# Second mixer of a two-block layer stack: the last steps of each head's scan one place later among the linear products

**Profile.** One profiled execution on the slowest core, in us unless ns is written; L12 is line 12 of the kernel. 1 busy time (PEld: TensorE's weight loads), 2 busy tenths in 40 slices (PEclk: granted clock), 3 DMA queues, 4 the chain that ended last, 5 costly groups with the idle time before them and its releaser, 6 DMA issues.

```text
span 2115.4 us, 35679 instructions
## 1 busy us (share of the span) xinstructions
PE 1989.9 (94%) x15123; PEld 1591.5 (75%) x15123; DVE 1275.6 (60%) x2191; ACT 811.3 (38%) x1267; POOL 0.2 (0%) x4
## 2 busy tenths in 40 slices
PE   6998888899999999999999999999998799999998
PEld 5876555667788787788888888888887585887876
DVE  6623777555437565677777777777777734334433
ACT  4364333543224334534333343433434324332323
POOL 0000000000000000000000000000000000000000
PEclk9999889999999999999999999999999899999999
DMA  5330222325444332221211112121121032223221
GB/s 174 90 90 31 82 80 63 110 81 163 139 136 140 90 90 72 80 61 51 60 52 51 51 51 61 53 59 51 51 60 51 11 120 60 70 80 90 80 80 50
DMA packets 286160, 164.68 MB, mean 78 GB/s; under 512 B 6348, under 2 KB 283570, under 8 KB 286002
## 3 DMA queue, kind: packets, MB, share of 16 engines
q1 hardware_dynamic: 285492, 162.22, 26.0%
q10 hardware_dynamic: 510, 0.18, 0.0%
HBM read 160.29 MB, written 2.10 MB: 77 GB/s over the span
## 4 chain that ended last, share of the span: by engine, by line
PE 81%; DVE 10%; ACT 4%; issue 3%; DMA 1%; ACTq 0%; SPq 0%; DVEq 0%
PE bank L481 19%; PE bank L483 18%; PE bank L482 18%; PE bank L498 2%; PE bank L500 2%; PE bank L499 2%; PE bank L895 2%; PE bank L1035 1%; PE bank L943 1%; ACT wh L1106 1%; PE bank L926 1%; PE bank L464 1%; DMA stage<-in_w_up 1%; PE bank L903 1%; DVE wl L1621 1%
## 5 line engine op out<-in xcount | busy, mean ns | idle before, releaser
L1621 DVE TENSOR_TENSOR wl<-stage,wh 128x1024 fp32r<-128x1024 f32 (+1 forms) x246 | 298.5, 1215 | 500.1 <-ACT wh L1106 500.0
L481 PE MATMUL bank<-hh,wh 128*128 128x512 f32 x1384 | 564.8, 408 | 0.0
L1106 ACT ACTIVATE wh<-stage 128x1024 fp32r<-128x1024 f32 (+1 forms) x246 | 257.6, 1049 | 788.1 <-PE bank L483 482.5
L483 PE MATMUL bank<-hh,wl 128*128 128x512 f32 x1384 | 542.3, 392 | 0.0
L482 PE MATMUL bank<-hl,wh 128*128 128x512 f32 x1384 | 542.2, 392 | 0.0
L481 PEld LDWEIGHTS bank<-hh,wh 128*128 128x128 f32 x1384 | 260.9, 189 | 58.4 <-issue 6.4
L483 PEld LDWEIGHTS bank<-hh,wl 128*128 128x128 f32 x1384 | 260.8, 188 | 56.7
L482 PEld LDWEIGHTS bank<-hl,wh 128*128 128x128 f32 x1384 | 261.5, 189 | 48.2 <-issue 1.0
L481 PE MATMUL bank<-gh,wh 128*128 128x512 f32 x416 | 166.9, 401 | 16.7 <-DVE gl L1929 7.2
L482 PE MATMUL bank<-gl,wh 128*128 128x512 f32 x416 | 165.1, 397 | 0.0
L483 PE MATMUL bank<-gh,wl 128*128 128x512 f32 x416 | 165.0, 397 | 0.0
(11 more groups left out here) (379 smaller groups left out, 2691.5 us busy)
## 6 DMA issues: line engine op xcount, KB each, us to landing
stage<-in_hg_w_in SPq DMA_DIRECT2D x80, 512.0 KB, 3.6
stage<-in_ada_w SPq DMA_DIRECT2D x48, 512.0 KB, 3.9
stage<-in_w_up SPq DMA_DIRECT2D x44, 512.0 KB, 5.7
stage<-in_ft_w_in SPq DMA_DIRECT2D x32, 512.0 KB, 3.9
stage<-in_w_in SPq DMA_DIRECT2D x28, 512.0 KB, 3.8
stage<-in_w_down SPq DMA_DIRECT2D x16, 512.0 KB, 4.0
stage<-in_hg_w_out SPq DMA_DIRECT2D x16, 512.0 KB, 3.9
stage<-in_ft_w_out SPq DMA_DIRECT2D x16, 512.0 KB, 3.9
```

The lines of the kernel that those rows point to most:

```text
L481: pe.matmul(bank[t % NLIN][:], wh[:, s, k, :], xh[:, k, :], start=a, stop=False)
L483: mm = pe.matmul(bank[t % NLIN][:], wl[:, s, k, :], xh[:, k, :], start=False, stop=b)
L1106: do(A.activation(wh[:, l % NSPLIT, 0:nk, :], stage[:, u["slot"], 0:nk, :], ACT.Copy), "hi_ready")
L1621: do(X.tensor_tensor(wl[:, l % NSPLIT, 0:nk, :], stage[:, u["slot"], 0:nk, :], wh[:, l % NSPLIT, 0:nk, :].bitcast(F32), ALU.subtract), f"s ...
```

**Timings so far.**

| what | before |
|---|---|
| profiled execution, its own time | 2117.18 us |
| its span | 2115.4 us |
| mean granted TensorE clock | 0.975 |
| PE busy | 1989.9 us (94%) |
| VectorE busy / ScalarE busy | 1275.6 us (60%) / 811.3 us (38%) |
| chain that ended last, by engine | PE 81%, DVE 10%, ACT 4%, issue 3% |
| 1190 to 1440 us: PE busy, granted clock | 245.45 of 250 us, 1.00 |
| 1640 to 1680 us: PE busy, granted clock | 32.09 of 40 us, 0.84 |
| turn of the keys (L917) of two heads in succession | 1221.97 and 1271.63 us |
| from one linear product's start to the next's, chain of waits | 0.23 us |

**Task.**

```python
def hgrn_project(h, w_in, lb):
    p = (h @ w_in).reshape(B, N, HG_STREAMS, HG_HEADS, HG_HEAD_DIM)
    q = jax.nn.silu(p[0])
    f = lbh + (1.0 - lbh) * jax.nn.sigmoid(p[1:3])
    return q, 1.0 - f, jnp.log(f), p[3], p[4]

def step(S, inp):                       # one chunk of the recurrence
    qc, kc, vc, gc = inp
    b = jnp.cumsum(gc, axis=-2)
    decay = jnp.exp(jnp.where(causal, b[..., :, None, :] - b[..., None, :, :], -jnp.inf))
    scores = jnp.einsum('bhtc,bhtsc,bhsc->bhts', qc, decay, kc)
    o = scores @ vc + (qc * jnp.exp(b)) @ S
    S_new = exp(b_last) * S + (kc * jnp.exp(b_last - b))^T @ vc
    return S_new, o

def hgrn_readout(o, z, norm_g, w_out):
    y = rms_norm(o, norm_g) * jax.nn.silu(z)
    ...                                 # heads side by side, @ w_out
```

**Patch.** One more `yield` stands between `turn_keys` and `chunk_states`. The generator has 16 places where a head has 15. `chunk_states` and `inside` go from behind k = 1 of unit 4 to behind k = 5, and `output` from behind k = 5 to behind the unit's end. In the last head, both come one k later.

```diff
                 yield
                 turn_keys(g)
+                yield
                 yield
                 chunk_states(g)
                 inside(g)
                 yield
                 output(g)
                 yield
```

**After the run.** Faster: a run takes 1.1% less time than it did.

The changed kernel takes 2095.32 us (median of 6; 2091.43 to 2097.25) against 2118.82 us for the kernel before (median of 6; 2113.91 to 2122.8). The ratio is 0.9891, 95% interval 0.9875 to 0.9907: 1.1% faster. The forecast was 2104 us with a range of 2097 to 2112, so the direction was right and the size too small.

What follows compares the result with a forecast made beforehand. The prediction took TensorE to bound the stage, busy 245 of 250 us, so only its waits could change. Its terms summed to -14.3 us, giving 2104 us, range 2097 to 2112.

Steps and rivals of the forecast that it cites:

- The chain behind unit 4: Turn of the next values: output products behind unit 4 start VectorE's chain 1.8 us earlier, ending the usual 0.6 us wait: -8.7 us.
- The states' products: Products of the states: twelve more linear products ahead hide the 0.3 us wait for ScalarE's copy of turned keys: -4.7 us.
- The tail: After the last head's scan: its output comes one k later, with clock 0.84 and nothing to hide it: about +0.9 us.
- The last head: Last turn of the values, no unit 0 ahead: the 3.0 us wait for y_pre shrinks by 1.8 us.
- 0.9 us to spare for the state updates: Output's wait for the states: updates end 3.0 us behind their products' start, with 3.9 us of work before the output.

**Why the time fell, and why by more than forecast.**

**The main cause.** In what follows, unit 4 is the last group of 24 linear products of a head, k counts the eight steps of three products in a unit, and the mean-square product is TensorE's sum over the squared output. TensorE bounds the heads' stage, and it had two short waits in every head: one ahead of the products of the states, for ScalarE's copy of the turned keys, and one ahead of the turn of the next values, for VectorE's last step on the head before (y_pre, the output times silu of z). Moving the last steps one place later took away both: with the output alone moved the kernel was 13.8 us faster from the first head's scan to the end, with the states' products alone moved 8.4 us, with both 21.2 us. After the change TensorE is busy for 250.00 us of the 250 us between 1190 and 1440 us (245.45 us before), at a granted clock of 1.00 in both, and a head takes 48.29 us instead of 49.64 us.

**The chain behind unit 4: the mechanism right, the price too low.** The forecast said that 1.8 us of output products, once behind unit 4, let ScalarE's and VectorE's chain (high weights, sigmoid, low weights, silu, context, y_pre) start 1.8 us earlier against TensorE, more than the wait at the turn of the next values. It did: y_pre moved from 1.48 us behind the start of the mean-square product to 0.34 us ahead of it, by 1.82 us. The wait was priced by the profile's idle figure, about 0.6 us a head, 8.7 us in all. By the starts of the products it was 0.76 us (1.62 us from the mean-square product to the turn of the values, less 0.86 us without a wait), 10.6 us over 14 heads.

**The states' products: the term that was mis-sized most.** The forecast said that twelve more linear products ahead of them would hide the wait for the turned keys. That held, but it priced the wait at 0.3 us a head, 4.7 us in all, again from the idle figure. The products started 0.69 us behind the one ahead, where the step is 0.23 us, so 0.46 us was lost; and the stretch of the states' products itself fell from 1.44 to 1.33 us when it no longer waited in its middle for the second half of the keys. Together that is 0.57 us, 8.6 us over 15 heads. A kernel in which these products alone moved confirmed it with 8.4 us.

**The tail: too dear.** The forecast charged 0.9 us for the last head, whose output comes one k later. From its turn of keys the output did come 0.82 us later (4.41 to 5.23 us), but the first product that waits for the head's final result came only 0.11 us later (20.41 to 20.52 us): ScalarE squares the output after the high weights of the third unit, and that was the later of the two in both kernels. The whole stretch to the end grew by 0.4 us. Even that is not resolved: with the output alone moved, which comes one k later in the last head too, the stretch was 0.1 us shorter than before (448.36 us), and with the states' products alone moved, where the last head has the added place as well, 0.7 us longer (449.21 us).

**The last head: the amount right, the wait not.** The forecast took 1.8 us off the 3.0 us for which the last turn of the values waits for y_pre. The stretch between the last two turns of keys did fall by 2.23 us, of which 0.57 us are the states' products: 1.7 us are left. But the wait for y_pre stayed (3.05 us before, 3.29 us after). The one that fell is ahead of it, the mean-square product's wait for ScalarE's square of the output, from 2.18 to 0.69 us. With no further unit behind unit 4, the turn of the values starts 7.28 us after unit 4's last linear product in both kernels, and the output's 1.70 us now pass inside that time.

**The sum.** Fourteen heads gave 19.4 us (14 times 1.34, by which the usual head of 49.63 us got shorter, and 0.6 for two heads that had taken 0.3 and 0.4 us longer), the last one 2.2 us, the tail took back 0.4 us: 21.2 us where the terms of the forecast gave 14.3. Of these 6.9 us the states' products are 3.9, the turn of the next values about 2, the two long heads 0.6 and the tail 0.5. Between the medians lie 23.5 us. With 21.2 us the time would have been 2097.6 us, just inside the range that the forecast gave; the other 2.3 us are in no trace. They are no larger than the scatter of the 923 us ahead of the stage, which the change does not touch: 916.8 to 924.3 us.

**Where it was safe.** The gap between the states' products and the output shrinks from twelve linear products to six, and the forecast saw 0.9 us to spare for the state updates. Measured: the last update ends at 1221.77 us and the output starts at 1222.46 us, 0.7 us to spare; the products in between took 3.6 us and not 3.9 us. The fuller TensorE did not lose clock: it was busy for 675.00 instead of 661.94 us of the 675 us between 925 and 1600 us, at a granted clock of 1.00 in both kernels; over the whole kernel the clock is 0.974 against 0.975.

Most of the error, about 4.8 of the 6.9 us, has one root: waits of TensorE were summed from an idle time that starts where the trace shows a product to end. A linear product is shown with 0.40 us and followed by the next after 0.23 us, so 0.17 us of the wait ahead of the states' products is hidden in the duration; at the turn of the values 0.60 us are shown as idle where 0.76 us were lost. Ahead of the states' products the trace shows 0.29 us of idle beside 0.46 us of delay.

**What a cheaper edit showed.** With TensorE's order left alone and only the low weights (1.22 us) put behind y_pre on VectorE, the same wait shrank by 0.65 us a head, but 0.2 us came back at the levels, the last head gained only 0.5 us, and the kernel gained 5.6 us in the stretch from the first turn of keys to the end, against 13.8 us with the output moved. VectorE's work behind unit 4 could move up here only to its next input from ScalarE, the sigmoid (y_pre started 0.66 us earlier against the mean-square product, not 1.22), and y_pre was not all that the next scan needs from VectorE.

**What to carry to other kernels.**

Where work of the bounding engine is interleaved with a side chain, ask which of its pieces stand ahead of an event that other engines hang on, and put those that nobody waits for soon behind it: 1.7 us of products moved behind a unit's end brought the chain that starts there 1.8 us forward. Price a wait of TensorE by the distance between starts less what the same distance is without a wait, not by the idle column: the one here showed 0.29 us for 0.46 us lost. Look at both ends of a shortened distance: here six linear products still left 0.7 us for the state updates.

**What the runs showed of the hardware.**

- Inside a unit, linear products of 512 columns at a granted clock of 1.00 mostly follow each other every 0.22 to 0.24 us, while each is shown with 0.39 to 0.40 us. In the changed kernel the last 22 steps of the unit behind the output above go from 1224.47 to 1229.47 us, 0.227 us each.
- A TensorE that is busy all the time cost no clock here: the changed kernel shows it busy for 675.00 of the 675 us between 925 and 1600 us at a granted clock of 1.00, the kernel before for 661.94 us, also at 1.00. Behind 1600 us, where TensorE waits in the last head, the clock is lower in both (up to 1640 us 0.82 with 29.04 of 40 us busy in the changed kernel, 0.91 with 34.48 of 40 us in the kernel before).
- In the kernel before, two of the 14 heads took 0.3 to 0.4 us longer than the rest (49.89 and 50.01 us beside 49.64), and one to four did in each of the experiments (48.98, 49.01 and 49.00 us beside 48.66 with both the states' products and the low weights moved). In the changed kernel all 14 lie between 48.29 and 48.30 us. In the kernel before the extra time stands at the two waits that the change takes away: in one head 1.90 us instead of 1.62 us ahead of the turn of the values, in the other 0.98 us instead of 0.69 us ahead of the states' products. What makes the awaited work late in these heads was not tried, and that the changed kernel's slack absorbs it is only argued.
